# Running the end of each summed product, and the norm behind it, token block by token block

**Trace summary.** The page is one execution under the profiler, slowest core; times in us unless marked ns, Lnnn a source line. Parts: engine busy times, 40 slices in busy tenths (PEclk is TensorE's granted clock), DMA queues, the critical chain, the costliest instruction groups (busy, mean ns, idle before and its releaser), DMA issues.

```text
span 3795.5 us, 47724 instructions
## 1 busy us (share of the span) xinstructions
PE 3307.0 (87%) x20372; PEld 2907.9 (77%) x20372; DVE 1802.9 (48%) x2428; ACT 1350.7 (36%) x1507; POOL 770.0 (20%) x311
## 2 busy tenths in 40 slices
PE   8898899999978789999968899778974687997898
PEld 6666499999967578999967898677962366886797
DVE  2232343333352353444464554534659953665365
ACT  0111133333422234434433554644540014443454
POOL 0000012222211012222221222111214421222122
PEclk9999999999989789999989999889986899998999
DMA  8343645656544354555534455143540133454353
GB/s 285 134 144 122 199 144 181 209 183 206 188 145 133 100 170 164 177 190 180 191 117 139 157 182 181 48 143 112 178 150 12 56 97 136 156 178 139 117 178 117
DMA packets 423093, 572.85 MB, mean 151 GB/s; under 512 B 9024, under 2 KB 363344, under 8 KB 422752
## 3 DMA queue, kind: packets, MB, share of 16 engines
q1 hardware_dynamic: 416928, 547.39, 43.6%
q0 software_dynamic: 5952, 22.39, 1.6%
HBM read 568.70 MB, written 1.05 MB: 150 GB/s over the span
## 4 chain that ended last, share of the span: by engine, by line
PE 72%; DVE 14%; ACT 5%; issue 5%; DMA 1%; POOL 1%; DVEq 0%; ACTq 0%; POOLq 0%
PE bank L481 18%; PE bank L482 18%; PE bank L483 18%; PE bank L484 14%; DVE ARENA L1799 5%; PE bank L534 4%; DVE ARENA L1811 3%; ACT parts L1281 2%; PE bank L489 2%; ACT ARENA L1289 1%; DVE X L1811 1%; DVE ARENA_R L1811 1%; DVE ARENA L1833 1%; POOL parts L1073 1%; ACT ARENA_R L1289 1%
## 5 line engine op out<-in xcount | busy, mean ns | idle before, releaser
L481 PE MATMUL bank<-ARENA_R,parts 128*128 128x256 f32 x4160 | 1181.3, 284 | 63.8 <-DVE ARENA_R L1811 28.1
L1073 POOL TENSOR_TENSOR parts<-ring,parts 128x2048 fp32r<-128x2048 f32 x137 | 636.7, 4647 | 2685.1 <-ACT parts L1281 2685.1
L482 PE MATMUL bank<-ARENA_R,parts 128*128 128x256 f32 x4160 | 1174.8, 282 | 0.0
L483 PE MATMUL bank<-ARENA_R,parts 128*128 128x256 f32 x4160 | 1174.3, 282 | 0.0
L1786 DVE TENSOR_TENSOR parts<-ring,parts 128x2048 fp32r<-128x2048 f32 x275 | 671.4, 2447 | 859.2 <-ACT parts L1281 859.2
L1281 ACT CAST parts<-ring 128x2048 fp32r<-128x2048 f32 x412 | 779.2, 1901 | 363.2 <-PE bank L483 330.4
L481 PEld LDWEIGHTS bank<-ARENA_R,parts 128*128 128x128 f32 x4160 | 790.8, 190 | 73.5 <-DVE ARENA_R L1811 30.8
L482 PEld LDWEIGHTS bank<-ARENA_R,parts 128*128 128x128 f32 x4160 | 790.9, 190 | 2.7
L483 PEld LDWEIGHTS bank<-ARENA_R,parts 128*128 128x128 f32 x4160 | 790.4, 190 | 0.0
L481 PE MATMUL bank<-parts,ARENA_R 128*128 128x512 f32 x1216 | 484.7, 399 | 14.2 <-DVE ARENA_R L1811 10.7
L482 PE MATMUL bank<-parts,ARENA_R 128*128 128x512 f32 x1216 | 480.9, 396 | 0.0
(11 more groups left out here) (145 smaller groups left out, 2437.8 us busy)
## 6 DMA issues: line engine op xcount, KB each, us to landing
ring<-in_ffn_w_up SPq DMA_DIRECT2D x88, 1024.0 KB, 5.2
ring<-in_moe_w_gate SPq DMA_DIRECT2D x64, 1024.0 KB, 5.6
ring<-in_moe_w_up SPq DMA_DIRECT2D x64, 1024.0 KB, 5.4
ring<-in_moe_w_down SPq DMA_DIRECT2D x64, 1024.0 KB, 5.1
ring<-in_w_ada SPq DMA_DIRECT2D x56, 1024.0 KB, 5.2
ring<-in_ffn_w_down SPq DMA_DIRECT2D x44, 1024.0 KB, 5.0
ring<-in_xa_wkv SPq DMA_DIRECT2D x32, 1024.0 KB, 5.4
ring<-in_a_w_in SPq DMA_DIRECT2D x16, 1024.0 KB, 5.5
```

Source lines behind the costliest of these rows:

```text
L481: eng.matmul(o, l.hi, r.hi, start=start, stop=False)
L482: eng.matmul(o, l.hi, r.lo, start=False, stop=False)
L483: return eng.matmul(o, l.lo, r.hi, start=False, stop=stop)
L1073: eng.tensor_tensor(p[:, 1, 0:size], w, p[:, 0, 0:size].bitcast(F32), ALU.subtract) \
```

**Old kernel.**

- median of 3 runs: 3802.76 us (3798.57, 3802.76, 3803.48)
- the profiled execution: 3797.29 us, span 3795.5 us
- PE busy: 3307.0 us (87%), 20372 matmuls; mean granted clock 0.932
- DVE busy: 1802.9 us (48%)
- ACT busy: 1350.7 us (36%)
- POOL busy: 770.0 us (20%)
- chain that ended last: PE 72%, DVE 14%, ACT 5%, issue 5%, DMA 1%, POOL 1%

**Task.**

```python
def first_block(x, ...):             # layer 0: mLSTM, MoE; layer 1: MoBA attention, MoE
    for layer in range(2):
        y = mixer(modulate(x, shift, scale))
        x = layer_norm(alpha * x + gate * y, ln_g[layer, 0], ln_b[layer, 0])
        y = moe_ffn(modulate(x, shift, scale))          # 16 experts
        x = layer_norm(alpha * x + gate * y, ln_g[layer, 1], ln_b[layer, 1])

def rms_norm(x, g):
    return x * rsqrt(mean(x * x, axis=-1) + EPS) * g

def second_block(x, mem, ...):
    h = x
    for i in range(4):               # mixers: pool, stick-breaking, S5, pool
        h = h + mixer(rms_norm(h, mix_norm_g[i]))
        h = h + memory_cross_attention(rms_norm(h, xa_norm_g[i]), rms_norm(mem, mem_norm_g[i]), wq, wkv, wo)
        h = h + conv_glu_ffn(rms_norm(h, ffn_norm_g[i]), w_up, conv_w, conv_b, w_down)
    return rms_norm(h, final_norm_g)
```

**Change tried.** It has five parts.

1. **The last two units block by block.** A new `to_tokens_last` runs the last two units A, B of the twelve products as A and B for block 0, then A and B for block 1. The number of matmuls is the same.
2. **The norm block by block.** `add_and_norm` adds two banks, norms that block (Square, Sqrt with the scale and EPS inside it, so that DVE's scaling is gone; reciprocal; rows in two halves of 512 columns), then does the same for block 1. The transposes wait for half a block's rows each. `residual` writes its rows in halves too. The squares now go to the tile of the normed rows (`ARENA`), not to `RT`.
3. **The parts made ahead.** For the last unit of these products ACT and DVE no longer call `high_ahead` and `low_ahead`. The second unit of the next stage therefore gets its high part, and its low part where DVE makes it, after the norm and the parts of the normed rows. POOL's calls stay.
4. **Gains a stage ahead.** The cross attention's gains go to `ROWB`, which is free in the second block; the others to `ROWG`. Each is loaded when the norm before it in the same tile has been written.
5. **The output** leaves in two transfers, one for each block.

```diff
+            def to_tokens_last(parts_of, *key):
+                last_two = []
+                for t in range(TT):
+                    for i in range(2):
+                        if t == 0:
+                            last_two.append((*parts_of(i), len(new.units) - 1))
+                        w, src, k0, n = last_two[i]
+                        for h in range(2):
+                            b = 2 * t + h
+                            for k in range(2):
+                                last = mm(banks[b][:, :], src[:, k0 + k, t * P:(t + 1) * P],
+                                          w[:, k, h * 512:(h + 1) * 512], False, i == 1 and k == 1)
...
+                        if t == TT - 1:
+                            new.units[n]["taken"] = sums.n
...
@@ channels
-                        pe.wait_ge(vector.sem, vector.at(*key, "rows", t))
+                        pe.wait_ge(vector.sem, vector.at(*key, "rows", t, k))
@@ POOL: ffn, cross, and the loop over the layers
-                load_gain(("ffn", layer), A["ffn_norm_g_2"][layer], "xa", layer, "rows", 1)
+                after = ("ffn", layer, "rows", 1, 4)
+                if layer + 1 < DEPTH2:
+                    load_gain(("mix", layer + 1), A["mix_norm_g_2"][layer + 1], *after)
+                else:
+                    load_gain(("final",), A["final_norm_g_2"], *after)
...
-                load_gain(("xa", layer), A["xa_norm_g_2"][layer], *mixed)
+                load_gain(("ffn", layer), A["ffn_norm_g_2"][layer], *mixed)
...
-                load_gain(("mix", layer), A["mix_norm_g_2"][layer], *mixed)
+                if layer == 0:
+                    load_gain(("mix", layer), A["mix_norm_g_2"][layer], "ln3", "done")
+                load_gain(("xa", layer), A["xa_norm_g_2"][layer],
+                          *(("ln3", "done") if layer == 0 else ("xa", layer - 1, "rows", 1, 4)))
@@ ACT
-            def rms_scalar(src, *key):
-                c = STAT[:, 32:34]
+            def rms_scalar(src, squares, *key, after=None):
                 for t in range(TT):
-                    act(RT[:, :], src[:, t, :], ACT.Square, *key, "square", t, acc=c[:, t:t + 1])
-                sc.wait_ge(vector.sem, vector.at(*key, "mean"))
-                act(c, c, ACT.Sqrt, *key, "sqrt")
+                    c = STAT[:, 32 + t:33 + t]
+                    if after is not None:
+                        sc.wait_ge(vector.sem, vector.at(*after(t)))
+                    act(squares(t), src[:, t, :], ACT.Square, *key, "square", t, acc=c)
+                    act(c, c, ACT.Sqrt, *key, "sqrt", t, bias=STAT[:, 36:37], scale=1.0 / D)
...
@@ ACT and DVE: out_product; the same is done for mlstm_out, the MoE's down and ffn_d
-                for s in range(4):
+                for s in range(3):
                     high_ahead((*key, s))
...
@@ ACT: pool_mixer
+                rms_rows(PO.xn, "mix", layer, after=after)
                 fence(*(("moe", 1) if layer == 0 else ("ffn", layer - 1)))
                 project_heads(XA.XK, *early, units_=[0], on="A")
-                rms_rows("mix", layer, after=after)
@@ DVE
-            def rms(src, dst, gain, *key):
-                c = STAT[:, 32:34]
-                ve.wait_ge(scalar.sem, scalar.at(*key, "square", TT - 1))
-                ts(c, c, 1.0 / D, RMS_EPS, ALU.mult, ALU.add, *key, "mean")
-                ve.wait_ge(scalar.sem, scalar.at(*key, "sqrt"))
+            def rms(t, src, dst, gain, *key):
+                c = STAT[:, 32 + t:33 + t]
+                ve.wait_ge(scalar.sem, scalar.at(*key, "sqrt", t))
                 recip(c, c)
...
+                for k in range(0, KD, 4):
+                    s = slice(k * P, (k + 4) * P)
...
+                        stt(dst[:, t, s], src[:, t, s], c, tile[:, s], ALU.mult, ALU.mult, *key, "rows", t, k)
@@
-            def add_acc(sum_key, *key):
+            def add_and_norm(sum_key, key, dst, *norm_key):
                 for t in range(TT):
                     for h in range(2):
...
+                    rms(t, X, dst, norm_key, *norm_key)
```

More of the change, by code:

```diff
@@ L1239, in _ @@
                 ffn(layer)
-            load_gain(("final",), A["final_norm_g_2"], "ffn", DEPTH2 - 1, "rows", 1)
-            gp.wait_ge(vector.sem, vector.at("result"))
-            load("out", out.rearrange("(t p) n -> p t n", p=P), X[:, :, :])
-            gp.wait_ge(landed["out"], 16)
+            for t in range(TT):
+                gp.wait_ge(vector.sem, vector.at("final", "rows", t, 4))
+                load("out", out[t * P:(t + 1) * P, :], X[:, t, :])
+            gp.wait_ge(landed["out"], 16 * TT)
         @block.scalar
@@ L2437, in s5 @@
                 vector.named("end", "mix", layer)
+                for t in range(TT):
+                    rms(t, X, XA.xn[2], ("xa", layer), "xa", layer)
             def cross(layer):
```

145 lines of the change are left out of this document (85 added, 60 removed).

**Forecast.** PE, busy 3307 of 3795.5 us, bounds the kernel, so only its idle time can be won. Terms sum to −37.4: 3759.9 from the profiled 3797.3, 3765.4 with 5.5 added for the median; range 3750 to 3787.

**After the run.** Run time went down by 0.57%.

The changed kernel took 3779.4 us (median of four runs, 3775.8 to 3782.0), the kernel before on the same chip 3800.8 (3798.6 to 3803.5): a ratio of 0.9943, 95% interval 0.9926 to 0.9960, 21 us less. It was forecast to be faster, at 3765, within 3750 to 3787. So the direction and the range held, and of the forecast gain of 37 us a good half came.

The account below looks back on a forecast made before the run.

Parts of the forecast that it names:

- The chain of block 1: After a product's end, block 1's add, norm and low parts let the next projection start 4.4 us earlier.
- The two places that lose: Second MoE to pool mixer 0, +5.5 us (late gain); FFN 2 to pool mixer 3, +3.8 (POOL's last unit).
- the memory parts: Stick-breaking to cross attention 1: DVE's eight memory parts take 4.3 us instead of 8.65, projection earlier, −7.9 us.
- the gains: Earlier loads remove gain waits: 4.1 us of each −7.0 and −6.8 at FFNs 1 and 3; −2.1, −2.4 after pool mixers.
- the term for the clock: 1.5 us charged in each of five places behind norms for matmuls at a lowered PE clock, bounds 0 and 3.
- My first rival: Behind the norms the clock keeps up, so five charges of 1.5 us fall away: −44.9, 3758 us; chance 0.17.
- the prediction's own rule: At a product's end, the last unit's parts are needed at E − 8.4, not E − 5.6; E is when PE goes idle.
- The first three layer norms: They end a unit earlier; with PE's other waits behind them, −3.1, −2.4 and −2.4 us remain.
- The second rival: Ten ordinary places give half: block 0's rows held under POOL's low parts, more last units late; 3784 us, chance 0.15.
- The other side: Run ahead not made up: POOL's low parts late in all 44 FFN units, +62 us against −37, 3828; chance 0.05.
- Two signs of being wrong: PE's waits for POOL's parts beyond 30 us in all; first stretches behind norms at 0.50 where they ran at 1.00.
- the signs of being right: Include PE idle about 4 us before cross-attention transposes, memory parts in 4.3, FFN 2's last unit waiting about 3.5 for POOL.

Follow-up runs that it names:

- e3: Kernel before with only part 4, two gain tiles loaded a stage ahead: 3789.2 us, 10.7 faster than the kernel before.
- e5: Changed kernel with part 3 undone behind the second MoE alone: 3773.6 us, 5.7 faster than the changed kernel.
- e4: Changed kernel plus unread 128-column filler matmuls behind each block's transposes at the RMS norms: 3772.8 us, 6.6 faster than the changed kernel.
- e10: Kernel before plus six filler matmuls behind the transposes at FFN and stick-breaking norms and cross attentions 1 and 2: 3795.7 us, 4.3 faster.
- e11: Changed kernel, part 3 undone behind second MoE and FFN 2, each FFN's last-unit parts made earlier, no filler: 3767.2 us, ratio 0.9915 to the kernel before.
- e6: Changed kernel with ACT and DVE making the parts of each FFN's last unit earlier: 3774.5 us, 4.9 faster than the changed kernel.
- e1: Changed kernel with part 3 undone in all twelve products: 3811.8 us, 32.5 slower than the changed kernel.

**Why the prediction was right, and where it fell short.**

**What held.** The chain of block 1 was forecast to let the projection start 4.4 us earlier. Read from aligned matmuls, the projections of FFNs 0 and 2 start 4.1 us earlier against the end of the stage before. The two places that lose (+5.5 and +3.8, measured +5.6 and +4.9) and the memory parts (−7.9, measured −7.8) held, though at the second place 2.6 of the 4.9 are PE's own time, which nothing was charged for; so did the gains, which e3 shows alone at −10.7. At pool mixer 0 POOL waits in order for a cast that has moved, and e5 undoes it. At pool mixer 3 the last unit costs 3.7 and the second key unit 2.7, and the rows come 2.2 earlier: the sum is near, its parts are larger than I had them (2.8 and 1).

**What failed: the term for the clock.** "I charge 1.5 us where before showed full clock or where the break gets much shorter": 7.5 in all, in five places, with a rival in which it is none. PE's own time grew by 14.8 and 11.8 us in two executions. From the projection's start on, FFNs 0 and 2 lose 2.9 and 2.7 us, nearly twice the charge; of FFN 2's, 1.3 are lost further on, behind a wait of 3.4 us inside the FFN. FFNs 1 and 3 lose 1.5, as charged. At cross attention 2 nothing was charged, since no product of units ends there, and 4.7 us were lost: its idle time fell by 1.3, as forecast, and its total rose by 3.4. Of these, 3.0 go in the projection and 1.7 inside the attention, where the 4 us from 3170 show 0.60 in the changed kernel and the same matmuls, from 3182 on, 1.00 before.

The price had been taken from a window at 0.77; the stretch starts at 0.50. And the rule by which I placed it was wrong. I had looked for places where a wait gets much shorter, but cross attention 2 only goes from 7.66 to 5.98, and its projection starts at 0.50. Its form is nearly the same before and after: one wait, sixteen transposes, a wait of about 2 us, the projection. It lost 4.6 to 4.7 us in every traced kernel with the new norm and without filler, and nothing in e3, so it is no accident; but what in the new order decides it stays open.

That the loss is the clock's, and belongs to the change, e4 and e10 show together: filler in the idle pieces brings 1.00 to every projection and takes the loss away in the changed kernel, and at FFNs 0, 2 and 3 and here takes nothing in the kernel before. That it comes from cutting one wait into two is not shown: e3, whose one wait is whole, starts FFN 0's projection at half clock as well, and e5 and e11 lose other amounts than the changed kernel where their programs are the same.

The Trainium skill ("TensorE: Matmul & The Clock Gate", Part 1: The HAM clock gate) has activity as what releases the throttle; the filler's windows at 1.00 agree. My first rival read from it that a shorter break must be better at the clock. The 0.50 behind the shorter break contradicts this reading, not the page. The prediction also says that the first of the earlier trace rows does not show a throttle at all. That row begins where the throttle ends: the windows above show 0.50 under the transposes ahead of it.

**Uncounted: last units of FFNs 1 and 3.** I had checked FFN 0 (0.9, measured 0.9) and FFN 2 and taken the others as in time. They cost 1.5 us each. DVE's hidden product is held up under a POOL operation, and the unit is now needed half a unit earlier. The Trainium skill ("SBUF — State Buffer", SBUF: two separate sides) tells of this lock, and the row above agrees (2.02 for 0.69). The trace of before already had the row (2.01 at 2801.16, and again at the end of FFN 3), and the prediction's own rule gives the wait from it. The last low part ended at 2805.67 + 2.29 = 2807.96, E is 2820.32 − 5.28 = 2815.04, and E − 8.4 is 2806.6: 1.3 late, measured 1.38. In the kernel before it was needed at E − 5.6 = 2809.4 and in time. e6 gives it back.

**Counted twice: FFNs 1 and 3.** I added 4.1 for the gain and 4.4 for the chain. But 4.4 is the difference from a place where DVE's low part had held up the adds (four in a row from 2097.18 in the earlier trace rows); at FFN 1 they were on time. From the earlier trace rows the projection started 14.3 us behind the end of the product (2624.90 in the trace, the product's end at 2619.81 − 9.24 = 2610.57), and my own 6.9 gives 7.4, not 8.5. Measured were 7.1 and 6.9.

**Smaller.** The first three layer norms gave 1.7, 1.8 and 2.2 of 3.1, 2.4 and 2.4; no run followed that up. The gain at cross attention 3 gave 0.7 of 2.4, because a value projection lies in that wait: PE waited only 2.03 us there before, and 1.20 after. e3 shows the 0.7 too.

**The sum.** From −37.4: FFN entries 0 and 2 came short by 3.3, 2.6 of it the clock beyond the charge, and cross attention 2 by 4.7, all of it the clock; FFNs 1 and 3 by 2.7, counted twice; FFN 1's end and S5 by 2.2, of which 1.5 is the last unit; layer norms and cross attentions 0 and 3 by 4.4; the ends of FFNs 0 and 2 by 1.7; three places by 0.3 together; the end gave 1.0 more, although its last unit cost 1.5. That leaves −19.1, or −17.8 with what stands ahead of the first matmul, beside −21.4 of the medians. How S5's stretch splits (3.2 busy in one profile, 1.2 in the other, the same total) stays open; no run was aimed at it.

**The rivals, and the luck in the range.** The clock keeping up (0.17) came out the opposite way. The second rival, half of the gain hidden (0.15), had 3784, and the measured 3779.4 lies nearer to it than to 3765. Its first mechanism did not come: all 48 half rows of the RMS norms took 0.75 us, none held up under POOL. Its second came in part, with last units 1.5 late in two more FFNs. The rest of its number was met by the clock and by what was counted twice, so that the range held the result for reasons that it had only partly been drawn for.

The other side, POOL's units late all through the FFNs, did not come: apart from the 16.5 us at pool mixer 0, PE's waits for POOL are 17.6 us in 14 places, against 15.0 in 14 before. Two signs of being wrong that the prediction names did come, though: these waits are 34.1 us in all, over its 30, which with 15.0 before left no room for the wait at pool mixer 0 (16.5) that follows from its own forecast there; and first stretches behind norms run at 0.50 where they ran at 1.00, which is the failure of the clock's term. Of the signs of being right, PE's wait ahead of the transposes behind the cross attentions is 2.40 rather than 4, the memory parts take 4.60 for 4.3, and the wait at FFN 2's last unit is 3.52 for 3.5.

**What to carry to other kernels.**

When waits of a matrix engine are moved or cut, look at the granted clock in the stretch that follows, window by window, in before and after: here the half clock began at about the same time as before, but lasted longer and came to lie on the projection instead of on a wait and transposes. How much it costs changed from kernel to kernel at the same place, so put no fixed price on it; cheap filler in the gaps took it away, worth 15 us of 3767 in one order of the program and 7 of 3779 in another. When an engine's run ahead is withheld, follow every other engine whose program waits in order for what it would have made, and withhold or keep it stage by stage: it was worth 32 us over all stages and cost 6 at one. When a product's last units are reordered so that a part completes early, the last unit is needed earlier by the same time; check its parts in each copy of the stage, not in one; the trace of before had the time for all four.

**What the runs showed that I had not expected.**

The three edits of order give 12.1 us together and 12.1 as a sum, though two of them had not added (8.0 of 10.6), and by place the agreement is two differences that cancel. The filler's value went from 6.6 to 15.3 us, less than half of it with its places. And e1 shows that the same two lines in ACT's and DVE's programs turn a change that gains 21 us into one that loses 12: ACT waits for a tile that PE now holds half a unit longer.
